# The middle rows of an expert gather written as loops on TensorE, VectorE and ScalarE

## The chip, the cores and the metric

The kernel runs on one core of one Trainium2 chip. The metric is device time in microseconds of one execution, lower is better, given as the median of several executions. A core has four computing engines that run their own instruction streams: TensorE (PE in the profile, its weight loads PEld), VectorE (DVE), ScalarE (ACT) and GpSimd (POOL); a fifth, SyncE (SP), here only starts transfers. They meet at semaphores. Sixteen DMA engines of the core move data between HBM and the on-chip memory, and also bring in the engines' instructions.

## The reference, cut to what matters

One decoder block on 256 tokens of width 1024, in float32: attention with its projections first, then a layer that picks experts by product keys. The part around the change is the last step of that layer. Each token has 8 heads with 16 chosen experts each, so 128 experts of a table of 16384, and

```python
a = jnp.einsum('cd,chkd->chk', hc, u_tab[ec])   # one dot product per token and expert
w = gc * jax.nn.gelu(a)                         # gc: softmax of the scores
return jnp.einsum('chk,chkd->cd', w, v_tab[ec]) # weighted sum of the experts' v rows
```

The table is random access: for each token and expert one row `u` and one row `v` of 1024 float32 each.

## The kernel before, in words

128 tokens lie on the 128 partitions, so the 256 tokens are two tiles of 128. A "row" of the gather (numbered n = 0 to 255, constant `ROWS`) is one expert of every token of one tile: a transfer of 128 x 2048 float32, 1 MB, `u` and `v` side by side (the tensor `peer_uv` is built that way). Rows 0 to 127 belong to tile 0, rows 128 to 255 to tile 1. Each row passes through four engines:

1. GpSimd starts an indirect DMA for it (L594) into one of up to 16 places. `plan_buffers` gives each row its place (`table[n]`: the name of the place, how many rows it held before, and which row held it last). The start waits until TensorE has added the row that held the place last (`s_added`), and until the experts' numbers `eid` are there.
2. VectorE waits for the landing (one semaphore for each place, `s_uv[name]`, 16 counts for each row) and forms the dot product in one pass over 128x1024 (L1016, in `dots`), into a column of `adot`.
3. ScalarE does two rows at a time (`weights_of`): gelu of two columns (L1294), a multiplication by the softmax weight for each (L1299, into `ew`), and for each a diagonal matrix `diag` (L1306, 128x128, from the identity). There are `ND` = 8 diagonals; a diagonal is free when the row eight before has been added. The last `ALONE` = 4 pairs are done row by row.
4. TensorE multiplies the diagonal with the `v` half of the row and accumulates in PSUM `ps_y` (L1620, in `add_rows`): two matmuls of 128x512, recorded as four.

The engines' streams are written out row by row in Python, so each row has instructions of its own, with constants in its waits. Between the rows other stages are laid at numbered pairs (`behind`, the table `SLOT`): on TensorE and ScalarE the queries of the later heads (L1590, L1600, L1264), on VectorE the choice of experts for the next heads. The last of these stages on VectorE and ScalarE stands behind pair 74 (rows 148 and 149). After row 127 and after row 255 VectorE takes the sum out of PSUM (`finish`, L1027 and L1029) and SyncE stores it. The last `SPLIT` = 2 rows fetch `u` and `v` in two transfers.

Of the kernel before, what the change touches and what calls it, by code (L numbers as in the profile page):

```python
# [10 lines left out]
ALU = mybir.AluOpType  # L11
ACT = mybir.ActivationFunctionType
AX_X = mybir.AxisListType.X

P = 128
# [3 lines left out]
HEADS = 8  # L19
TOPK = 16  # L20
# [7 lines left out]
ND = 8  # L28
# [35 lines left out]
PAIRS = TOPK // 2  # L64
# [4 lines left out]
ROWS = 2 * HEADS * TOPK  # L69

SPLIT = 2

ALONE = 4

GROUPS = [[(0, 1), (1, 1), (2, 2), (4, 2), (6, 2)], [(0, 2), (2, 2), (4, 2), (6, 2)]]

# [17 lines left out]
def plan_buffers():  # L94

    order, waiting = [], list(BUFFERS)
    fills, last, table = {}, {}, []
    for n in range(ROWS):
        while waiting and waiting[0][1] <= n:
            order.insert(0, waiting.pop(0)[0]) if n else order.append(waiting.pop(0)[0])  # L100
        name = order.pop(0)
        order.append(name)
        table.append((name, fills.get(name, 0), last.get(name)))
        fills[name] = fills.get(name, 0) + 1
        last[name] = n
    return table


def lay(behind, slot, stage):

    behind.setdefault(slot, []).append(stage)
# [61 lines left out]
def block_kernel(nc, x, small, b_ada, b_fgate, norm2_g, ada_t, in_t, up_t, out_t, peer_t, keys_t, peer_uv, out):  # L173
# [3 lines left out]
    HALF = D // 2  # L177
    NG = TILES * HEADS
# [12 lines left out]
    assert [chunk_no[key] % NW for key in (("up", 0), ("up", 1), ("out", 0), ("out", 1))] == [2, 3, 0, 1]  # L191

    table = plan_buffers()

    with ExitStack() as ctx:
        def sb(name, shape, dt=F32):
            return ctx.enter_context(nc.sbuf_tensor(name, shape, dt))

        def sem(name):
            return ctx.enter_context(nc.semaphore(name))  # L200
# [19 lines left out]
        diag = sb("diag", [P, ND, P])  # L220
# [9 lines left out]
        h2 = gates[:, 0, :, :].rearrange("p a n -> p (a n)").rearrange("p (t d) -> p t d", t=TILES)  # L230
# [44 lines left out]
        ident = sb("ident", [P, P])  # L275
        ones = sb("ones", [P, P])
        mask = sb("mask", [P, T])
# [14 lines left out]
        g_sb = sb("g_sb", [P, NG * TOPK])  # L292
        eid = sb("eid", [P, NG * TOPK], I32)
        late_id = sb("late_id", [P, 2, SPLIT], I32)

        adot = mask[:, 0:2 * TOPK]
        gel = mask[:, 2 * TOPK:3 * TOPK]
        ew = mask[:, 3 * TOPK:4 * TOPK]

        banks = [ctx.enter_context(nc.psum_tensor(f"bank{b}", [P, 512], F32)) for b in range(NB)]  # L300
        ps_y = ctx.enter_context(nc.psum_tensor("ps_y", [P, D], F32))
# [302 lines left out]
        def _(dve):  # L604
# [385 lines left out]
            behind = {}  # L990
# [16 lines left out]
            def run(slot):  # L1007
                for stage in behind.get(slot, ()):
                    stage()

            def dots(pair):

                for n in (2 * pair, 2 * pair + 1):
                    dve.wait_ge(s_uv[table[n][0]], 16 * (table[n][1] + 1))
                    at = n % (2 * TOPK)
                    dve.tensor_tensor_reduce(u_row(n), u_row(n), h2[:, n // P, :], 1.0, 0.0,  # L1016
                                             ALU.mult, ALU.add, adot[:, at:at + 1]).then_inc(s_dot, 1)

            def finish(t):

                for h in range(2):
                    if h == 0:
                        dve.wait_ge(s_half, t + 1)
                    else:
                        dve.wait_ge(s_added, (t + 1) * HEADS * TOPK)
                    cut = slice(h * HALF, (h + 1) * HALF)
                    dve.tensor_tensor(tmp[:, h, :], ps_y[:, cut], rows[:, 4, cut], ALU.mult).then_inc(s_ytaken, 1)  # L1027
                    dve.wait_ge(s_ytaken, 2 * t + h + 1)
                    dve.tensor_tensor(x_sb[:, t, cut], x_sb[:, t, cut], tmp[:, h, :], ALU.add).then_inc(s_yrow, 1)  # L1029
                dve.wait_ge(s_yrow, 2 * t + 2)  # L1030
# [18 lines left out]
                lay(first_behind, half, lambda half=half: out_part(1, half))  # L1049
            lay(first_behind, 1, lambda: norm2(1))  # L1050
            lay(behind, HEADS * PAIRS, lambda: finish(0))
            for pair in range(NG * PAIRS):
                dots(pair)
                for stage in first_behind.get(pair, ()):
                    stage()
                run(pair)
            finish(1)


        @block.scalar  # L1060
        def _(act):
# [23 lines left out]
            for k in range(KD):  # L1085
                key = ("xT", 1, k // 4)
                ins = act.activation(hT[:, k, P:2 * P], bank(key)[:, (k % 4) * P:(k % 4 + 1) * P],
                                     ACT.Identity, scale=a1[:, k:k + 1], bias=mod[:, k:k + 1])
# [194 lines left out]
                gt = g_sb[:, t * P + h * TOPK:t * P + (h + nh) * TOPK]  # L1283
                act.activation(gt, gt, ACT.Exp).then_inc(s_g1, 1)

            gelus = [0]

            def weights_of(rows_):

                first, count = rows_[0], len(rows_)  # L1290
                at = first % (2 * TOPK)
                some = slice(first % TOPK, first % TOPK + count)
                act.wait_ge(s_dot, first + count)
                act.activation(gel[:, some], adot[:, at:at + count], ACT.Gelu_apprx_tanh).then_inc(s_gelu, 1)  # L1294
                gelus[0] += 1
                act.wait_ge(s_gelu, gelus[0])
                for n in rows_:
                    c_ = n % TOPK
                    act.activation(ew[:, c_:c_ + 1], g_sb[:, n:n + 1], ACT.Copy,  # L1299
                                   scale=gel[:, c_:c_ + 1]).then_inc(s_ew, 1)  # L1300
                for n in rows_:
                    c_ = n % TOPK
                    act.wait_ge(s_ew, n + 1)
                    if n >= ND:
                        act.wait_ge(s_added, n - ND + 1)
                    act.activation(diag[:, n % ND, :], ident[:], ACT.Copy,  # L1306
                                   scale=ew[:, c_:c_ + 1]).then_inc(s_diag, 1)

            def expert_weights(pair):

                if pair >= NG * PAIRS - ALONE:
                    for n in (2 * pair, 2 * pair + 1):
                        weights_of((n,))
                else:
                    weights_of((2 * pair, 2 * pair + 1))

            behind = {}
            for t in range(TILES):
# [14 lines left out]
            def run(slot):  # L1333
                for stage in behind.get(slot, ()):
                    stage()
# [13 lines left out]
            for h in range(2):  # L1349
                to_tT(1, "mixT", h)  # L1350
            choice(0, 0)
            for pair in range(NG * PAIRS):
                expert_weights(pair)
                run(pair)


        @block.tensor
        def _(pe):
# [92 lines left out]
            for key in z_order(TILES):  # L1451
                if key == "f":
                    b = fill(key)
                    for k in range(KD):
                        ins = pe.matmul(b[0:HEADS, 0:T], wf[:, k, :], hT[:, k, :], start=(k == 0), stop=(k == KD - 1))
                    done(ins)
                elif key == "Fcol":
                    pe.wait_ge(s_F, 1)
                    b = fill(key)
                    for t in range(TILES):  # L1460
                        ins = pe.transpose(b[:, t * HEADS:(t + 1) * HEADS], fx[0:HEADS, 1, t * P:(t + 1) * P],
                                           ident[0:HEADS, 0:HEADS])
# [3 lines left out]
                elif key[0] == "z":  # L1466
                    c_, t = key[1:]
# [136 lines left out]
            behind = {}  # L1604
# [6 lines left out]
            def add_rows(pair):  # L1611

                for n in (2 * pair, 2 * pair + 1):
                    first, last = n % P == 0, n % P == P - 1
                    pe.wait_ge(s_diag, n + 1)
                    if n >= ROWS - SPLIT:
                        pe.wait_ge(s_late_v[n - ROWS + SPLIT], 16)
                    for h in range(2):
                        cut = slice(h * HALF, (h + 1) * HALF)
                        ins = pe.matmul(ps_y[:, cut], diag[:, n % ND, :], v_row(n)[:, cut], start=first, stop=last)  # L1620
                        if h == 0 and last:
                            ins.then_inc(s_half, 1)
                    ins.then_inc(s_added, 1)

            attention()
            for n in range(3):
# [20 lines left out]
            for n in range(2):  # L1647
                out_part(1, n)
            ada_row(GATE2[1])
            for pair in range(NG * PAIRS):  # L1650
                for stage in behind.get(pair, ()):
                    stage()
                if pair == HEADS * PAIRS:
                    pe.wait_ge(s_ytaken, 2)
                add_rows(pair)
# [50 lines left out]
```

## Time and profile before

| | |
|---|---|
| median of 3 executions | 900.75 us (900.59 to 900.79) |
| the profiled execution | 900.84 us, of which its span 899.0 us |
| PE busy | 779.8 us (87% of the span) |
| DVE busy | 613.0 us (68%) |
| ACT busy | 346.6 us (39%) |
| POOL busy | 291.1 us (32%) |
| DMA | 336.70 MB, mean 375 GB/s |

The span is what the profiler sees of the program, from its first to its last record; the 1.84 us beside it lie outside. The gather begins at 236 us of the span. "Busy" of an engine counts instructions that compute. A chain of waits, further below, follows the work that ended last back through whatever released it.

### The profile page before, as it was taken

To read this page: it belongs to the slowest core of one execution; us is meant where nothing else is said; L and a number is where in the kernel's file an instruction comes from. 1 tells how busy PE (TensorE), PEld (TensorE's weight loads), DVE (VectorE), ACT (ScalarE), POOL (GpSimd) and SP (SyncE) were. 2 spreads that over 40 slices of the span, in tenths; PEclk is the share of its full clock that TensorE was granted. 3 is DMA by queue.
4 is the path that set the end of the run, shared out by engine and by line. 5 is a ranking of instruction groups with operands and counts; after the bars stand their busy time and mean duration, and the time that the engine had idled before them with its cause. 6 is when DMAs were issued, how large, how long until landed. Compare 5 with 4: busy or idle time off the path is not lost.

```text
span 899.0 us, 8440 instructions
## 1 busy us (share of the span) xinstructions
PE 779.8 (87%) x2526; PEld 420.1 (47%) x2526; DVE 613.0 (68%) x1420; ACT 346.6 (39%) x1027; POOL 291.1 (32%) x279
## 2 busy tenths in 40 slices
PE   4999999999999999999997888787777777777777
PEld 2377877667556556565652333333323232223232
DVE  6788798964587967748669788668744444444445
ACT  3458687862244342423423232322322222222222
POOL 4000000000244454553546344453443434333320
PEclk9999999999999999999998888898899999999999
DMA  9978454689499999999999999999999999999995
GB/s 371 425 268 296 160 208 195 236 337 397 150 387 422 390 423 420 411 421 421 421 421 421 421 422 420 422 422 420 422 421 422 421 423 420 421 423 422 421 422 217
DMA packets 44100, 336.70 MB, mean 375 GB/s; under 512 B 4884, under 2 KB 5012, under 8 KB 7320
## 3 DMA queue, kind: packets, MB, share of 16 engines
q0 software_dynamic: 37152, 268.45, 72.1%
q1 hardware_dynamic: 6888, 67.72, 19.1%
q8 instruction: 20, 0.33, 0.1%
q14 instruction: 24, 0.20, 0.1%
q10 hardware_dynamic: 16, 0.00, 0.0%
HBM read 335.11 MB, written 1.05 MB: 374 GB/s over the span
## 4 chain that ended last, share of the span: by engine, by line
PE 49%; DMA 35%; DVE 10%; ACT 3%; issue 2%; POOL 1%; SPq 0%; DVEq 0%; POOLq 0%; ACTq 0%
DMA ring<-in_peer_uv,eid 26%; PE ps_y L1620 22%; DMA rows<-in_peer_uv,eid 6%; PE bank L1590 6%; PE bank L1556 3%; DVE ring L1016 3%; PE bank L1431 2%; PE bank L1433 2%; PE bank L1432 2%; DMA ring<-in_ada_t 2%; PE bank L1571 2%; PE ps_y L1431 1%; PE ps_y L1433 1%; PE ps_y L1432 1%; PE bank L1476 1%
## 5 line engine op out<-in xcount | busy, mean ns | idle before, releaser
L1620 PE MATMUL ps_y<-ring,diag 128*128 128x512 f32 x572 | 282.0, 634 | 57.2 <-ACT diag L1306 57.2
L594 POOL DMA_INDIRECT ring<-in_peer_uv,eid x142 | 159.0, 1119 | 421.5 <-DVE eid L922 225.0
L1016 DVE CUSTOM_DVE_ANT_0 ring<-ring,gates 128x1024 f32<-128x1024 f32 x143 | 173.3, 1225 | 102.3 <-DMA ring<-in_peer_uv,eid 101.5
L1620 PEld LDWEIGHTS ps_y<-ring,diag 128*128 128x128 f32 x572 | 111.5, 201 | 208.7 <-issue 122.2
L1294 ACT ACTIVATE mask<-mask 128x2 f32<-128x2 f32 (+1 forms) x132 | 26.7, 203 | 374.3 <-DVE mask L1016 374.1
L1306 ACT ACTIVATE diag<-ident,mask 128x128 f32<-128x128 f32 x256 | 87.3, 387 | 0.3
L1620 PE MATMUL ps_y<-rows,diag 128*128 128x512 f32 x136 | 61.8, 597 | 7.6 <-ACT diag L1306 7.6
L1299 ACT ACTIVATE mask<-g_sb,mask 128x1 f32<-128x1 f32 x256 | 61.9, 287 | 4.3
L1016 DVE CUSTOM_DVE_ANT_0 rows<-rows,gates 128x1024 f32<-128x1024 f32 x34 | 41.3, 1224 | 31.7 <-DMA rows<-in_peer_uv,eid 31.6
L651 DVE TENSOR_TENSOR w_lo<-ring,w_hi 128x512 fp32r<-128x512 f32 x76 | 50.8, 686 | 11.0 <-PE bank L1433 9.4
L1111 ACT ACTIVATE w_hi<-ring 128x512 fp32r<-128x512 f32 x76 | 45.6, 626 | 24.5 <-PE bank L1433 23.9
L636 DVE SCALAR_TENSOR_TENSOR rows<-ring,silu,rows 128x512 f32<-128x512 f32 x64 | 47.7, 749 | 3.3 <-DMA ring<-in_ada_t 2.2
L1620 PE MATMUL ps_y<-kz,diag 128*128 128x512 f32 x88 | 40.1, 598 | 5.6 <-ACT diag L1306 5.6
L1620 PEld LDWEIGHTS ps_y<-rows,diag 128*128 128x128 f32 x136 | 25.2, 190 | 41.9 <-issue 27.0
L594 POOL DMA_INDIRECT rows<-in_peer_uv,eid x34 | 35.5, 1043 | 26.7 <-PE ps_y L1620 21.1
L1620 PE MATMUL ps_y<-gates,diag 128*128 128x512 f32 x72 | 34.6, 602 | 7.7 <-ACT diag L1306 7.7
L1016 DVE CUSTOM_DVE_ANT_0 kz<-kz,gates 128x1024 f32<-128x1024 f32 x22 | 26.7, 1224 | 18.8 <-DMA kz<-in_peer_uv,eid 18.8
L1431 PE MATMUL bank<-w_hi,hT_hi 128*128 128x512 f32 x88 | 36.1, 410 | 0.0
L1433 PE MATMUL bank<-w_lo,hT_hi 128*128 128x512 f32 x88 | 34.3, 390 | 0.0
L1432 PE MATMUL bank<-w_hi,hT_lo 128*128 128x512 f32 x88 | 34.3, 390 | 0.0
L594 POOL DMA_INDIRECT kz<-in_peer_uv,eid x22 | 22.7, 1032 | 32.7 <-PE ps_y L1620 19.2
L1620 PE MATMUL ps_y<-spare,diag 128*128 128x512 f32 x52 | 25.2, 606 | 8.9 <-ACT diag L1306 7.6
(229 smaller groups left out, 1191.2 us busy)
## 6 DMA issues: line engine op xcount, KB each, us to landing
ring<-in_ada_t SPq DMA_DIRECT2D x11, 2048.0 KB, 9.8
ring<-in_in_t SPq DMA_DIRECT2D x10, 2048.0 KB, 10.5
ring<-in_up_t SPq DMA_DIRECT2D x2, 2048.0 KB, 7.7
ring<-in_out_t SPq DMA_DIRECT2D x2, 2048.0 KB, 10.8
ring<-in_peer_uv,eid POOLq DMA_INDIRECT x142, 28.6
x_sb<-in_x SPq DMA_DIRECT2D x2, 1024.0 KB, 10.1
ring<-in_ada_t SPq DMA_DIRECT2D x2, 1024.0 KB, 21.4
kz<-in_peer_t SPq DMA_DIRECT2D x1, 2048.0 KB, 19.2
```

Of the source, the lines that this page charges most:

```text
L594: pool.indirect_dma_start(uv_row(n), None, peer_uv, bass.IndirectOffsetOnAxis(ap=eid[:, n:n + 1], axis=0)).then_inc(s_uv[name], 16)
L636: ins = dve.scalar_tensor_tensor(out=acc, in0=w, scalar=silu[:, k:k + 1], in1=acc, op0=ALU.mult, op1=ALU.add)
L651: dve.tensor_tensor(w_lo[:, j % NLO, :], w, w_hi[:, j % NHI, :].bitcast(F32), ALU.subtract).then_inc(s_w_lo, 1)
L1016: dve.tensor_tensor_reduce(u_row(n), u_row(n), h2[:, n // P, :], 1.0, 0.0, ALU.mult, ALU.add, adot[:, at:at + 1]).then_inc(s_dot, 1)
L1111: act.activation(w_hi[:, j % NHI, :], ring[:, no % NW, k, :], ACT.Copy).then_inc(s_w_hi, 1)
L1299: act.activation(ew[:, c_:c_ + 1], g_sb[:, n:n + 1], ACT.Copy, scale=gel[:, c_:c_ + 1]).then_inc(s_ew, 1)
L1306: act.activation(diag[:, n % ND, :], ident[:], ACT.Copy, scale=ew[:, c_:c_ + 1]).then_inc(s_diag, 1)
L1431: pe.matmul(spot, hT_hi[:, k, at], hi, start=(k == 0), stop=False)
L1432: pe.matmul(spot, hT_lo[:, k, at], hi, start=False, stop=False)
L1433: ins = pe.matmul(spot, hT_hi[:, k, at], lo, start=False, stop=(k == KD - 1))
L1590: ins = pe.matmul(b[:, j * P:(j + 1) * P], peer_block(m // 2, k)[:, at:at + P], tT[:, t, k, :], start=(k == 0), stop=(k == KD - 1))
L1620: ins = pe.matmul(ps_y[:, cut], diag[:, n % ND, :], v_row(n)[:, cut], start=first, stop=last)
```

## The change

Three stretches of rows become loops with 16 rows to an iteration: on TensorE rows 129 to 240 (`PE_LOOP`, seven iterations), on VectorE and ScalarE rows 150 to 245 (`LATE_LOOP`, six iterations). By then all 16 places are in use, so that the place of a row repeats every 16 rows, and no other stage is laid between the rows. The loop's register holds the row number; the waits in the body compare with that register plus a constant, and the softmax weight is read at an address taken from it. The head of each loop is placed at slot 0 of a block of 256 instruction slots (`head_slot`), and the code ahead is followed by a branch to it. All other rows stay written out. GpSimd's stream is untouched.

Besides, on ScalarE, `weights_of` waits for free diagonals once for each pair and not once for each row: the wait, for the later of the two rows, stands now ahead of the last `ew` of the pair, and neither `diag` waits for TensorE. `adot` has 16 columns in place of 32, and `s_gelu` counts rows, not pairs.

```diff
+CYCLE = 16
+PE_LOOP = (129, 241)
+LATE_LOOP = (150, 246)
...
-        adot = mask[:, 0:2 * TOPK]
+        adot = mask[:, 0:TOPK]
...
+            def dot(n, landed):
+
+                dve.wait_ge(s_uv[table[n][0]], landed)
+                at = n % TOPK
+                dve.tensor_tensor_reduce(u_row(n), u_row(n), h2[:, n // P, :], 1.0, 0.0,
+                                         ALU.mult, ALU.add, adot[:, at:at + 1]).then_inc(s_dot, 1)
...
-            for pair in range(NG * PAIRS):
+            assert max(behind) < LATE_LOOP[0] // 2
+            for pair in range(LATE_LOOP[0] // 2):
                 dots(pair)
...
+            with nc.Fori(LATE_LOOP[0], LATE_LOOP[1] - CYCLE + 1, CYCLE, engines=[dve.engine], head_slot={dve.engine: 0}) as row:
+                for n in range(LATE_LOOP[0], LATE_LOOP[0] + CYCLE):
+                    dot(n, row + (16 * (table[n][1] + 1) - LATE_LOOP[0]))
+            for pair in range(LATE_LOOP[1] // 2, NG * PAIRS):
+                dots(pair)
...
+            def weights_of(first, count, row):
+
+                at = first % TOPK
                 some = slice(first % TOPK, first % TOPK + count)
-                act.wait_ge(s_dot, first + count)
-                act.activation(gel[:, some], adot[:, at:at + count], ACT.Gelu_apprx_tanh).then_inc(s_gelu, 1)
-                gelus[0] += 1
-                act.wait_ge(s_gelu, gelus[0])
-                for n in rows_:
-                    c_ = n % TOPK
-                    act.activation(ew[:, c_:c_ + 1], g_sb[:, n:n + 1], ACT.Copy,
+                act.wait_ge(s_dot, row + count)
+                act.activation(gel[:, some], adot[:, at:at + count], ACT.Gelu_apprx_tanh).then_inc(s_gelu, count)
+                act.wait_ge(s_gelu, row + count)
+                for r in range(count):
+                    c_ = first % TOPK + r
+                    if r == count - 1 and first >= ND:
+                        act.wait_ge(s_added, row + (count - ND))
+                    act.activation(ew[:, c_:c_ + 1], g_sb[:, bass.ds(row + r, 1)], ACT.Copy,
                                    scale=gel[:, c_:c_ + 1]).then_inc(s_ew, 1)
-                for n in rows_:
-                    c_ = n % TOPK
-                    act.wait_ge(s_ew, n + 1)
-                    if n >= ND:
-                        act.wait_ge(s_added, n - ND + 1)
-                    act.activation(diag[:, n % ND, :], ident[:], ACT.Copy,
+                for r in range(count):
+                    c_ = first % TOPK + r
+                    act.wait_ge(s_ew, row + (r + 1))
+                    act.activation(diag[:, (first + r) % ND, :], ident[:], ACT.Copy,
                                    scale=ew[:, c_:c_ + 1]).then_inc(s_diag, 1)
...
+            with nc.Fori(LATE_LOOP[0], LATE_LOOP[1] - CYCLE + 1, CYCLE, engines=[act.engine], head_slot={act.engine: 0}) as row:
+                for r in range(0, CYCLE, 2):
+                    weights_of(LATE_LOOP[0] + r, 2, row + r)
...
+            with nc.Fori(PE_LOOP[0], PE_LOOP[1] - CYCLE + 1, CYCLE, engines=[pe.engine], head_slot={pe.engine: 0}) as row:
+                for r in range(CYCLE):
+                    add_row(PE_LOOP[0] + r, row + (r + 1))
+            for n in range(PE_LOOP[1], ROWS):
+                add_row(n, n + 1)
```

On VectorE, at row 150 (behind the last choice of experts), the stream before reads as follows; each `ISA` pair is one row, the dot product and the reading of its sum:

```order
L1001 TENSOR_SCALAR late_id<-eid 128x2
L1016 ISA ring,mask<-ring,gates 128x1024 [waits uv_landed_R3a]
L1016 ISA mask 128x1
L1016 ISA ring,mask<-ring,gates 128x1024 [waits uv_landed_R3b]
L1016 ISA mask 128x1
L1016 ISA kz,mask<-kz,gates 128x1024 [waits uv_landed_Ka]
L1016 ISA mask 128x1
```

and at the same place in the changed kernel:

```order
L1010 TENSOR_SCALAR late_id<-eid 128x2
L1071 ISA
L1071 UNCONDITIONAL_BRANCH
L1071 ISA
L1024 ISA ring,mask<-ring,gates 128x1024 [waits uv_landed_R3a]
L1024 ISA mask 128x1
L1024 ISA ring,mask<-ring,gates 128x1024 [waits uv_landed_R3b]
L1024 ISA mask 128x1
L1022 REGISTER_ALU
L1024 ISA kz,mask<-kz,gates 128x1024 [waits uv_landed_Ka]
L1024 ISA mask 128x1
```

The rows' own instructions are the same; a branch leads to the loop's head, register arithmetic stands between some rows (four `REGISTER_ALU` in the 16 rows), and the body ends in one addition and a `COMPARE_AND_BRANCH`: 39 instructions in all. Ten rows and the end of the kernel, 25 more, follow the loop.

On ScalarE, one pair of rows in the middle of the stretch, before:

```order
L1294 ACTIVATE mask<-mask 128x2 [waits dot_ready]
L1299 ACTIVATE mask<-g_sb,mask 128x1 [waits gelu_ready]
L1299 ACTIVATE mask<-g_sb,mask 128x1
L1306 ACTIVATE diag<-ident,mask 128x128 [waits v_row_added,expert_weights_ready] x2
```

and the entry and first pair of the loop in the changed kernel:

```order
L1371 UNCONDITIONAL_BRANCH
L1371 ISA
L1310 ACT_TABLE_LOAD [waits dot_ready]
L1310 ACTIVATE mask<-mask 128x2
L1316 ISA [waits gelu_ready]
L1316 ACTIVATE mask<-g_sb,mask 128x1
L1315 REGISTER_ALU
L1316 ISA [waits v_row_added]
L1316 ACTIVATE mask<-g_sb,mask 128x1
L1321 ACTIVATE diag<-ident,mask 128x128 [waits expert_weights_ready] x2
```

The wait for `v_row_added` has moved from the diagonals to the step ahead of the second `ew`; `ISA` here is register arithmetic. A load of the function table now stands inside the body, behind its head, so that each of the six iterations has one.

## Rows read from the trace of the kernel before

**Rows 1.** The page: busy tenths and GB/s in 40 slices of the span.

```profile
PE   4999999999999999999997888787777777777777
...
GB/s 371 425 268 296 160 208 195 236 337 397 150 387 422 390 423 420 411 421 421 421 421 421 421 422 420 422 422 420 422 421 422 421 423 420 421 423 422 421 422 217
```

**Rows 2.** The chain that ended last, in order of time: start, us, what.

```profile
847.19 1.23 DVE ring L1016
849.51 2.00 PE ps_y L1620 x4
851.77 0.94 POOL extra L594
853.49 33.44 DMA ring<-in_peer_uv,eid
886.95 1.23 DVE ring L1016
889.23 4.57 PE ps_y L1620 x10
...
895.88 0.69 DVE x_sb L1029
```

**Rows 3.** DMA issues in the window 236 to 238.5 us: count, us to landing.

```profile
ring<-in_peer_uv,eid POOLq DMA_INDIRECT x2, 6.6
```

**Rows 4.** Busy time of each engine in two windows, with clock, DMA share, GB/s.

```profile
400.00:460.00 60.00, 59.95 (x262) 36.60 (x260) 43.12 (x114) 20.55 (x70) 21.92 (x19) 1.00 1.01 421
...
820.00:860.00 40.00, 29.82 (x66) 11.50 (x65) 19.98 (x33) 10.15 (x40) 15.29 (x17) 1.00 1.01 421
```

**Rows 5.** The page's groups of ScalarE's weights and diagonals: busy, mean ns, idle before.

```profile
L1306 ACT ACTIVATE diag<-ident,mask 128x128 f32<-128x128 f32 x256 | 87.3, 387 | 0.3
L1299 ACT ACTIVATE mask<-g_sb,mask 128x1 f32<-128x1 f32 x256 | 61.9, 287 | 4.3
```

**Rows 6.** Groups of ScalarE from 340 to 460 us: a function table load.

```profile
L1294 ACT ACT_TABLE_LOAD x2 | 2.6, 1283 | 0.0
```

**Rows 7.** Timeline from 744 to 751 us, one pair on ScalarE and TensorE.

```profile
744.14 3.70 PE L1620 MATMUL ps_y<-ring,diag 128*128 128x512 f32 x8 [1.27 <-ACT diag L1306]
...
748.05 0.20 ACT L1294 ACTIVATE mask<-mask 128x2 f32<-128x2 f32 x1 [3.67 <-DVE mask L1016]
748.28 0.48 ACT L1299 ACTIVATE mask<-g_sb,mask 128x1 f32<-128x1 f32 x2
```

**Rows 8.** The page's instruction queues: packets, MB, share of the DMA engines.

```profile
q8 instruction: 20, 0.33, 0.1%
q14 instruction: 24, 0.20, 0.1%
```

**Rows 9.** Instruction packets: at 625 us; at 750 and, word for word, 837; at 778.

```profile
q14 instruction: 1, 0.01, 2.1%
...
q14 instruction: 1, 0.01, 2.0%
...
q8 instruction: 1, 0.02, 6.7%
```

**Rows 10.** VectorE's timeline at those times: dot products and what they waited for.

```profile
624.07 1.23 DVE L1016 CUSTOM_DVE_ANT_0 rows<-rows,gates 128x1024 f32<-128x1024 f32 x1 [0.23 <-DMA rows<-in_peer_uv,eid]
627.53 1.23 DVE L1016 CUSTOM_DVE_ANT_0 rows<-rows,gates 128x1024 f32<-128x1024 f32 x1 [2.22 <-DMA rows<-in_peer_uv,eid]
...
749.27 1.23 DVE L1016 CUSTOM_DVE_ANT_0 ring<-ring,gates 128x1024 f32<-128x1024 f32 x1 [1.25 <-DMA ring<-in_peer_uv,eid]
752.72 1.22 DVE L1016 CUSTOM_DVE_ANT_0 ring<-ring,gates 128x1024 f32<-128x1024 f32 x1 [2.22 <-DMA ring<-in_peer_uv,eid]
...
777.60 1.23 DVE L1016 CUSTOM_DVE_ANT_0 ring<-ring,gates 128x1024 f32<-128x1024 f32 x1 [1.25 <-DMA ring<-in_peer_uv,eid]
780.07 1.23 DVE L1016 CUSTOM_DVE_ANT_0 ring<-ring,gates 128x1024 f32<-128x1024 f32 x1 [1.25 <-DMA ring<-in_peer_uv,eid]
...
837.24 1.23 DVE L1016 CUSTOM_DVE_ANT_0 kz<-kz,gates 128x1024 f32<-128x1024 f32 x1 [1.25 <-DMA kz<-in_peer_uv,eid]
839.73 1.23 DVE L1016 CUSTOM_DVE_ANT_0 gates<-gates 128x1024 f32<-128x1024 f32 x1 [1.25 <-DMA gates<-in_peer_uv,eid]
```

More of the change, by code:

```diff
@@ L193, in block_kernel @@
     table = plan_buffers()
+    for first, end in (PE_LOOP, LATE_LOOP):
+        assert all(table[n][0] == table[n + CYCLE][0] and table[n][1] + 1 == table[n + CYCLE][1]
+                   for n in range(first, end - CYCLE))
+        assert (end - first) % CYCLE == 0 and P < first and end <= ROWS - 2 * ALONE
+    assert CYCLE % ND == 0 and CYCLE == TOPK
     with ExitStack() as ctx:
@@ L1009, in run @@
                     stage()
+            def dot(n, landed):
[3 more added lines that the diff above has]
+                                         ALU.mult, ALU.add, adot[:, at:at + 1]).then_inc(s_dot, 1)
             def dots(pair):
                 for n in (2 * pair, 2 * pair + 1):
[L1014 to L1017, printed above, removed]
+                    dot(n, 16 * (table[n][1] + 1))
             def finish(t):
@@ L1284, in choice @@
                 act.activation(gt, gt, ACT.Exp).then_inc(s_g1, 1)
[L1286 to L1291, printed above, removed]
+            def weights_of(first, count, row):
+                at = first % TOPK
                 some = slice(first % TOPK, first % TOPK + count)
-                act.wait_ge(s_dot, first + count)
-                act.activation(gel[:, some], adot[:, at:at + count], ACT.Gelu_apprx_tanh).then_inc(s_gelu, 1)
-                gelus[0] += 1
-                act.wait_ge(s_gelu, gelus[0])
-                for n in rows_:
-                    c_ = n % TOPK
-                    act.activation(ew[:, c_:c_ + 1], g_sb[:, n:n + 1], ACT.Copy,
-                                   scale=gel[:, c_:c_ + 1]).then_inc(s_ew, 1)
-                for n in rows_:
-                    c_ = n % TOPK
-                    act.wait_ge(s_ew, n + 1)
-                    if n >= ND:
-                        act.wait_ge(s_added, n - ND + 1)
-                    act.activation(diag[:, n % ND, :], ident[:], ACT.Copy,
+                act.wait_ge(s_dot, row + count)
[6 more added lines that the diff above has]
+                    act.activation(ew[:, c_:c_ + 1], g_sb[:, bass.ds(row + r, 1)], ACT.Copy,
+                                   scale=gel[:, c_:c_ + 1]).then_inc(s_ew, 1)
+                for r in range(count):
+                    c_ = first % TOPK + r
+                    act.wait_ge(s_ew, row + (r + 1))
+                    act.activation(diag[:, (first + r) % ND, :], ident[:], ACT.Copy,
                                    scale=ew[:, c_:c_ + 1]).then_inc(s_diag, 1)
@@ L1312, in expert_weights @@
                     for n in (2 * pair, 2 * pair + 1):
-                        weights_of((n,))
+                        weights_of(n, 1, n)
                 else:
-                    weights_of((2 * pair, 2 * pair + 1))
+                    weights_of(2 * pair, 2, 2 * pair)
             behind = {}
@@ L1351, in _ @@
             choice(0, 0)
-            for pair in range(NG * PAIRS):
+            assert max(behind) < LATE_LOOP[0] // 2
+            for pair in range(LATE_LOOP[0] // 2):
                 expert_weights(pair)
                 run(pair)
+            with nc.Fori(LATE_LOOP[0], LATE_LOOP[1] - CYCLE + 1, CYCLE, engines=[act.engine], head_slot={act.engine: 0}) as row:
+                for r in range(0, CYCLE, 2):
+                    weights_of(LATE_LOOP[0] + r, 2, row + r)
+            for pair in range(LATE_LOOP[1] // 2, NG * PAIRS):
+                expert_weights(pair)
         @block.tensor
@@ L1609, in _, with add_row @@
                         lay(behind, slot, lambda t=t, m=m: queries(t, m))
[L1611 to L1623, printed above, removed]
+            def add_row(n, weighted):
+                first, last = n % P == 0, n % P == P - 1
+                pe.wait_ge(s_diag, weighted)
+                if n >= ROWS - SPLIT:
+                    pe.wait_ge(s_late_v[n - ROWS + SPLIT], 16)
+                for h in range(2):
+                    cut = slice(h * HALF, (h + 1) * HALF)
+                    ins = pe.matmul(ps_y[:, cut], diag[:, n % ND, :], v_row(n)[:, cut], start=first, stop=last)
+                    if h == 0 and last:
+                        ins.then_inc(s_half, 1)
+                ins.then_inc(s_added, 1)
             attention()
@@ L1649, in _ @@
             ada_row(GATE2[1])
[L1650 to L1653, printed above, removed]
-                    pe.wait_ge(s_ytaken, 2)
-                add_rows(pair)
+            assert max(behind) < PE_LOOP[0] // 2
+            for n in range(PE_LOOP[0]):
+                if n % 2 == 0:
+                    for stage in behind.get(n // 2, ()):
+                        stage()
+                if n == P:
+                    pe.wait_ge(s_ytaken, 2)
+                add_row(n, n + 1)
[3 more added lines that the diff above has]
+            for n in range(PE_LOOP[1], ROWS):
+                add_row(n, n + 1)
 _INS = ["x", "small", "b_ada", "b_fgate", "norm2_g", "ada_t", "in_t", "up_t", "out_t", "peer_t", "keys_t", "peer_uv"]
```

## The prediction, made before the changed kernel ran

> **What bounds the kernel now.** I read the slices first. From the 13th slice on (about 270 us) the transfers stand at 420 GB/s or close to it and stay there to the end, while TensorE falls from 9 tenths to 7 [rows 1]. So the gather looks bound by transfers, but TensorE at 9 tenths in the slices up to 460 us must be looked at apart. The windows do that: from 400 to 460 us TensorE is busy for 59.95 of 60 us and the DMA engines move 421 GB/s at the same time; from 820 to 860 us TensorE is busy for 29.82 of 40, VectorE for 19.98, ScalarE for 10.15, and the transfers still run at 421 GB/s [rows 4]. In the first of these stretches two things are nearly level; in the second, where the loops will be, only the transfers are full. A row is 128 x 2048 x 4 bytes = 1.049 MB, so at 421 GB/s one row takes 2.49 us. VectorE's timeline has the same step: its dot products start 2.49 us apart (837.24, 839.73) and each waits 1.25 us for a landing [rows 10]. From 752.72 us to the last such wait at 886.95 us there are 134.23 us; that is 54 steps of 2.486 us [rows 2, 10].
>
> The chain of waits tells how much slack stands behind that step. It goes round: a row's dot product, TensorE's matmuls, GpSimd's start of the next transfer into the freed place, 33.44 us until that lands, the next dot product; one round takes 886.95 - 847.19 = 39.76 us, which is 16 places x 2.485 us [rows 2]. Most of the 33.44 us is queueing: the first two rows of the gather, sent into a queue that was almost empty, took 6.6 us [rows 3]. So about 33.4 - 6.6 = 26.8 us, more than ten rows, can be lost between landing and reissue before a DMA engine runs dry. This is the number against which I set every delay that the change can bring.
>
> The end hangs on the last full row: dot product at 886.95 us, then diagonals and matmuls from 889.23 to 893.80, the sum taken out, the last of it at 895.88 + 0.69 us [rows 2]. None of this code is in a loop.
>
> **Removed.** No arithmetic, no byte of data and no transfer of data goes away. What goes is instruction bytes. The page has 20 packets of 0.33 MB in one instruction queue and 24 of 0.20 MB in the other, 0.1% of the DMA engines' time each [rows 8]. Spread evenly, all 0.53 MB would be 1.3 us at 421 GB/s; the loops save only a part of it. But it is not spread evenly, and here the trace was a surprise. At 625 and at 750 us there is a packet of the second queue, and just there VectorE's rows land late: 624.07 to 627.53 and 749.27 to 752.72, 3.46 and 3.45 us in place of 2.49, and the lost time is never made good, since from then on the step is 2.486 again [rows 9, 10]. At 837 us there is another packet of the same queue, and at 778 us a bigger one of the other queue, and the rows beside them keep their step: 837.24 to 839.73 is 2.49 us, 777.60 to 780.07 is 2.47 us [rows 9, 10]. I read this so: a row has landed when the slowest of 16 DMA engines has done its share; a packet of instructions delays the one engine that carries it by 0.96 us; if that is the engine that is already last, everything after is 0.96 us later, and if not, nothing is. The ones that count are 125 us apart. Between 627.53 and 749.27 VectorE passes 50 rows with two instructions each; what remains of the stretch is the end of the last choice of experts. At 837 us no such stage has just run. So I take the costly packets to be VectorE's own instructions, and the cheap ones ScalarE's and TensorE's.
>
> Now count VectorE's fetches in both kernels from row 150 on. Before: one, at 750 us; behind it are 57 rows or about 114 instructions, fewer than the stretch between the last two fetches held, and none follows. [...] One for one: 0 us. This is the main term, and I choose it over the gain of 0.96 us that "VectorE's code is shorter" suggests.
>
> TensorE and ScalarE lose some fetches, two or three each. By the rows at 778 and 837 us they cost nothing [rows 9, 10]; the bound is that one in place of VectorE's is -0.96 us.
>
> **Added.** Register additions, a branch for each 16 rows on each of three engines, on ScalarE a table load of 1.283 us for each iteration [rows 6]. The trace of before has no back edge of a loop, so I bound it: below by nothing, above by what the engine can lose. Per row of 2.486 us VectorE is free for about 1.25 us [rows 10]; TensorE waits 1.27 us for each pair of rows and needs 3.70 us for it, out of 4.97 [rows 7]; ScalarE is idle for 3.67 us ahead of each pair [rows 7]. The table load comes once in 8 pairs and fits into a single such gap. A single delay of some microseconds at a back edge is covered by the 26.8 us of queue, and TensorE makes up 1.27 us with each pair. All of it: 0 us, with the transfers as the cover. Without that cover a table load would cost 6 x 1.283 = 7.7 us.
>
> [...]
>
> **Moved.** ScalarE's wait for a free diagonal now asks, for the first row of a pair, for one more added row, and asks about 0.4 us sooner. Behind it on ScalarE stand both diagonals and the copies of the queries, for which TensorE waits. Does it bind? Before, the diagonals waited 0.3 us in total in 256 instructions and the weights 4.3 us [rows 5]: TensorE is never close to eight rows behind. In the middle of the loops the weights of a pair are made at 748.28, and TensorE has just ended the previous pair at 744.14 + 3.70 = 747.84 [rows 7]. So 0 us; the bound is 0.3 us gained, and for the loss the same mean wait on a few pairs, some 1 us, in a stretch that is covered too. The 16 columns of `adot` add no wait.
>
> **Sum.** Profiled execution 900.84 us, plus 0, 0, 0 and 0; the profiled one stands 0.09 us above the median of 900.75 us. Predicted: 900.75 us.
>
> **Rivals.**
> 1. *An extra fetch of VectorE at the entry* (the loop's head is aligned to 256 slots and may lie two blocks on): one more packet on the engine that is last, +0.96 us, 901.7 us. Speaks for it: VectorE's fetches come about every 128 instructions (50 rows of two and the stage between), and the alignment is to twice that. Within 0.2%. Chance 0.10.
> 2. *VectorE's fetch falls away with nothing in its place*, -0.96 us, 899.8 us. It needs the entry not to fetch ahead. Chance 0.06. Also within 0.2%.
> 3. *Slower: each taken back edge on VectorE fetches again.* The loop has five taken edges. If each brings in the block behind, that is 5 x 0.96 = 4.8 us, 905.6 us; with two blocks for each 9.6 us, 910.4 us. It decides from two extra fetches on (1.8 us is 0.2%). [...] Against: the target is in the block that is being run. Chance 0.08.
> 4. *Slower: waits on registers make TensorE the bound.* It has 4.97 - 3.70 = 1.27 us a pair to spare. If each row cost 1.0 us more (the sequencer held up, weights no longer loaded under the matmul before), a row would take 2.85 us, 0.36 more than the transfers, for 112 rows 41 us, 941 us. It decides from 0.63 us a row. Against: one register addition a row is little beside two matmuls. Chance 0.04.
> 5. *Faster by more than 0.2%: the fetches of all three engines count*, as the slots in which they fall may move them to the last DMA engine: three of them gone, 2.9 us, 897.9 us. Against: the rows at 778 and 837 us. Chance 0.06.
>
> **The numbers.** A measurement of this kernel can tell about 0.2%, 1.8 us, from no change. The forecast of no change has 0.66; with rivals 1 and 2, 0.82 lies between 899.4 and 902.6 us, my range. Faster 0.06, same 0.82, slower 0.12.
>
> **What would show it.** Right: the step of VectorE's dot products stays 2.486 us through the loops; a late landing of about 0.96 us at some 630 us beside the one at 627.5, and none at 750; GpSimd's transfers still take above 25 us to land in the loops; idle time ahead of L1321 stays near zero; fewer packets in both instruction queues. Wrong: a step of 3.4 us every 40 us (rival 3), a TensorE that is busy or stalled through the whole window from 600 to 860 us (rival 4), or a last landing that is more than 1.8 us from 886.95 us.

## The result, and the profile after

The changed kernel takes 902.76 us (median of 12 executions, 901.0 to 904.29) against 900.19 us of the kernel before in the same runs (899.29 to 900.91). The ratio is 1.0029, with a 95% interval of 1.0021 to 1.0036: slower by 2.6 us. The forecast was no change, 900.75 us in a range of 899.4 to 902.6, with a chance of 0.12 for slower. The profiled execution has a span of 900.8 us, 1.8 us above that of before. (The one of before is among its slower ones, 900.84 us against a median of 900.19, so the two traces show less than the 2.6 us of the medians.)

The first question is where in the span the 1.8 us arise. VectorE's dot products show it, since in the late part of the gather each waits for a landing. In VectorE's timeline of the changed kernel, row 149 (the last ahead of the loop) and row 253 (the last full one) read:

```profile
629.28 1.23 DVE L1024 CUSTOM_DVE_ANT_0 rows<-rows,gates 128x1024 f32<-128x1024 f32 x1 [2.20 <-DMA rows<-in_peer_uv,eid]
...
888.71 1.22 DVE L1024 CUSTOM_DVE_ANT_0 ring<-ring,gates 128x1024 f32<-128x1024 f32 x1 [1.22 <-DMA ring<-in_peer_uv,eid]
```

Before, these two stood at 627.53 and 886.95 us [rows 2, 10]. From one to the other it is 888.71 - 629.28 = 259.43 us now and was 259.42 us. The whole stretch with VectorE's and ScalarE's loops in it has kept its length to a hundredth of a microsecond, and the kernel is late by 1.75 us when it enters that stretch. The loss lies ahead of it, and ahead of TensorE's loop too, which begins at row 129: row 120 starts at 555.36 us now and started at 553.74, 1.62 us later.

The windows narrow it down. From 280 to 300 us, changed kernel (columns as in [rows 4]):

```profile
280.00:290.00 10.00, 7.25 (x39) 4.92 (x39) 5.32 (x10) 3.71 (x11) 6.25 (x5) 1.00 1.01 409
290.00:300.00 10.00, 9.97 (x43) 5.96 (x43) 7.54 (x37) 2.14 (x7) 3.75 (x4) 1.00 0.95 361
```

and the kernel before in the same windows:

```profile
280.00:290.00 10.00, 8.56 (x50) 6.20 (x50) 5.16 (x10) 2.92 (x11) 6.08 (x5) 1.00 1.01 419
290.00:300.00 10.00, 10.00 (x47) 6.17 (x46) 9.03 (x39) 3.02 (x11) 3.74 (x4) 1.00 1.00 400
```

TensorE is busy 1.3 us less in the first ten microseconds, and the transfers run at 361 in place of 400 GB/s in the next ten. The timeline of the changed kernel shows what TensorE waits for. These are rows 8 and 9 of the gather, which are written out and not in a loop:

```profile
279.51 0.08 DVE L1024 DVE_READ_ACCUMULATOR2_ANT mask<- 128x1 f32 x1
...
280.66 0.08 DVE L1024 DVE_READ_ACCUMULATOR2_ANT mask<- 128x1 f32 x1
...
280.82 1.28 ACT L1310 ACT_TABLE_LOAD   x1 [3.25 <-DVE mask L1024]
...
282.11 0.20 ACT L1310 ACTIVATE mask<-mask 128x2 f32<-128x2 f32 x1
282.35 0.48 ACT L1316 ACTIVATE mask<-g_sb,mask 128x1 f32<-128x1 f32 x2
282.73 0.68 ACT L1321 ACTIVATE diag<-ident,mask 128x128 f32<-128x128 f32 x2
...
283.17 3.70 PE L1640 MATMUL ps_y<-ring,diag 128*128 128x512 f32 x8 [2.75 <-ACT diag L1321]
...
293.62 0.94 POOL L603 DMA_INDIRECT ring<-in_peer_uv,eid  x1 [5.54 <-PE ps_y L1640]
```

The kernel before at that place:

```profile
277.37 1.28 ACT L1294 ACT_TABLE_LOAD   x1
...
280.61 0.20 ACT L1294 ACTIVATE mask<-mask 128x2 f32<-128x2 f32 x1 [1.96 <-DVE mask L1016]
...
281.67 3.70 PE L1620 MATMUL ps_y<-ring,diag 128*128 128x512 f32 x8 [1.41 <-ACT diag L1306]
...
292.12 0.93 POOL L594 DMA_INDIRECT ring<-in_peer_uv,eid  x1 [4.82 <-PE ps_y L1620]
```

The load of the gelu table ran at 277.37 us, while ScalarE had nothing to do but wait for the dot products. Now it starts at 280.82, behind that wait, and the gelu follows at 282.11 in place of 280.61. TensorE waits 2.75 us in place of 1.41, and a transfer that GpSimd issued at 292.12 is issued at 293.62. The queue of transfers is short here. Of those that the kernel before issued between 280 and 290 us, the window's view says:

```profile
ring<-in_peer_uv,eid POOLq DMA_INDIRECT x5, 8.7
```

A median of 8.7 us to landing is little above the 6.6 us of a queue that was almost empty [rows 3], and far from the 33.44 us late in the gather [rows 2].

The order of ScalarE's instructions says why. At these rows, before:

```order
L1294 ACT_TABLE_LOAD
L1294 ACTIVATE mask<-mask 128x2 [waits dot_ready]
```

and changed:

```order
L1310 ACT_TABLE_LOAD [waits dot_ready]
L1310 ACTIVATE mask<-mask 128x2
```

The gelu of a pair now adds 2 to its semaphore (`then_inc(s_gelu, count)`), so that the count is in rows, as the loop's register is. In the built program a gelu that adds 1 carries its wait for `dot_ready` itself; one that adds 2 does not, and the wait is an instruction of its own ahead of it. The number of instructions on the pages bears this out: 8440 before, 8564 when only the count of all 124 pairs of two rows is made 2 (first experiment below), and 8441 when that of one pair is. The table load is put right ahead of the gelu, and so ends up behind the wait. This holds for the written-out rows as for the loop.

As forecast, the page of the changed kernel has fewer instruction packets than the 20 and 24 of before [rows 8]:

```profile
q8 instruction: 17, 0.28, 0.1%
q14 instruction: 22, 0.18, 0.1%
```

### The profile page after: what moved, and what is told of

It is laid out like the page before. It is cut to its first block, busy times and chain, and to the rows that moved or that the text cites. A ratio compares the mean times of both kernels' runs of the same rounds, so it can differ in the third digit from the quotient of the medians.

```text
span 900.8 us, 8677 instructions
## 1 busy us (share of the span) xinstructions
PE 773.9 (86%) x2526; PEld 417.7 (46%) x2526; DVE 613.5 (68%) x1420; ACT 351.9 (39%) x1032; POOL 294.2 (33%) x279
## 4 chain that ended last, share of the span: by engine, by line
PE 44%; DMA 36%; DVE 13%; ACT 4%; issue 2%; POOL 1%; ACTq 0%; SPq 0%; DVEq 0%; POOLq 0%
DMA ring<-in_peer_uv,eid 29%; PE ps_y L1640 17%; DMA rows<-in_peer_uv,eid 6%; PE bank L1611 4%; DVE ring L1024 4%; PE bank L1577 3%; PE bank L1452 2%; PE bank L1454 2%; PE bank L1453 2%; PE bank L1592 2%; PE ps_y L1452 1%; PE ps_y L1454 1%; PE ps_y L1453 1%; PE ps_y L1416 1%; PE bank L1497 1%
## 5 line engine op out<-in xcount | busy, mean ns | idle before, releaser
L1640 PE MATMUL ps_y<-ring,diag 128*128 128x512 f32 x572 | 276.9, 624 | 66.7 <-ACT diag L1321 65.7
L1316 ACT ACTIVATE mask<-g_sb,mask 128x1 f32<-128x1 f32 (+1 forms) x256 | 61.9, 287 | 8.6
L1283 ACT ACTIVATE qp<-bank 128x256 f32<-128x256 f32 x16 | 6.1, 383 | 74.3 <-PE bank L1611 57.3
```

Source lines behind the costliest of these rows:

```text
L1316: act.activation(ew[:, c_:c_ + 1], g_sb[:, bass.ds(row + r, 1)], ACT.Copy, scale=gel[:, c_:c_ + 1]).then_inc(s_ew, 1)
```

## The experiments

Each was timed beside the kernel before on the same chip, and each ratio is to that kernel. In the expectations "T" is the theory just told, "L" that the loops are the cost, "M" that the merged wait is, and "F" the prediction's reading of the fetches.

### The count of 2 alone, without loops

```diff
-  ...Gelu_apprx_tanh).then_inc(s_gelu, 1)
-  gelus[0] += 1
+  ...Gelu_apprx_tanh).then_inc(s_gelu, count)
+  gelus[0] += count
```

> The kernel before, with one line changed: the gelu of a pair counts 2 on its semaphore in place of 1. No loop, no merged wait. In the changed kernel a count of 2 makes the wait for the dot products an instruction of its own, and the table load of 1.28 us stands behind it. Theory T (that load, late by the wait, is the cost, where the queue of transfers is 1 to 3 rows deep): slower by 2 to 3 us, 902.2 to 903.2, and the matmuls of the pair at 281 us start about 1.3 us later. Rival L (the loops cost it) and rival M (the merged wait costs it): no change, 900.2.

Measured: 901.88 us, ratio 1.0022 (1.0013 to 1.0031). The harm is there without a loop and without the merged wait, a little under the band that I gave. Its timeline repeats that of the changed kernel:

```profile
280.17 1.28 ACT L1294 ACT_TABLE_LOAD   x1 [3.25 <-DVE mask L1016]
...
282.52 3.70 PE L1620 MATMUL ps_y<-ring,diag 128*128 128x512 f32 x8 [2.76 <-ACT diag L1306]
```

### The changed kernel with the count of 1 in the written-out rows

```diff
+  if isinstance(row, int):
+      ...Gelu_apprx_tanh).then_inc(s_gelu, 1)
+      gelus[0] += 1
+      act.wait_ge(s_gelu, gelus[0])
+  else:
+      ...Gelu_apprx_tanh).then_inc(s_gelu_loop, count)
+      act.wait_ge(s_gelu_loop, row + (count - LATE_LOOP[0]))
```

> The changed kernel with loops, merged wait and 16 columns, but the gelu of the written-out pairs counts 1 again (the loop has a semaphore of its own that counts 2). In the written-out rows the table load stands ahead of the wait again; in the loop it stays behind it. T: 900.2 us, within 0.7 of the kernel before. L and M: 902.8, as the changed kernel.

Measured: 900.5 us, ratio 1.0006 (0.9997 to 1.0015). All loops are in, with six table loads behind a wait inside ScalarE's, and four fifths of the harm are gone; the interval holds 1, so whether the last fifth is there at all can't be told.

### The merged wait alone

```diff
+  if n == rows_[-1] and first >= ND:
+      act.wait_ge(s_added, n - ND + 1)
   act.activation(ew[:, c_:c_ + 1], ...
...
   act.wait_ge(s_ew, n + 1)
-  if n >= ND:
-      act.wait_ge(s_added, n - ND + 1)
```

> The kernel before with the wait for free diagonals merged per pair, nothing else. T and L: 900.2 us, no change (the waits never bind). M: slower by 1 us or more.

Measured: 900.23 us, ratio 1.0003 (0.9994 to 1.0012). No change.

### One late table load, and all the others

Here the gelu adds 2 only where the condition holds, and the kernel is otherwise that of before. First `first == 8`, the pair at 281 us:

> The kernel before, the gelu counting 2 at a single pair (rows 8 and 9, at 281 us), so that only its table load stands behind the wait. If that one pair is the whole harm: as e1, +1.9 us, 901.9, with 1.3 us more idle time of TensorE at 281 us and fewer GB/s from 290 to 300 us. If the harm is spread over all the loads: 900.3 or less than +0.7.

Measured: 902.02 us, ratio 1.0024 (1.0014 to 1.0033). One table load at one pair of 128 costs as much as all of them. Its windows:

```profile
280.00:290.00 10.00, 7.44 (x43) 5.53 (x44) 4.79 (x10) 3.84 (x12) 4.78 (x4) 1.00 1.01 420
290.00:300.00 10.00, 9.97 (x44) 5.96 (x43) 8.14 (x37) 2.52 (x10) 3.75 (x4) 1.00 0.98 365
```

TensorE's 7.44 us and the 365 GB/s are close to the changed kernel's 7.25 and 361. Then the reverse, every pair but that one:

> The reverse: the gelu counts 2 at every pair but rows 8 and 9, so all other table loads stand behind the wait. If the one pair is the whole harm: 900.1, no change; TensorE is busy or the queue of transfers is long wherever the others stand. If it is spread: +1 us or more.

Measured: 900.13 us, ratio 1.0006 (0.9997 to 1.0015), and in the trace the gap is closed:

```profile
280.00:290.00 10.00, 8.86 (x50) 6.51 (x51) 4.60 (x10) 3.31 (x12) 5.83 (x4) 1.00 1.02 424
290.00:300.00 10.00, 10.00 (x49) 6.41 (x48) 9.59 (x39) 2.64 (x11) 3.74 (x4) 1.00 1.01 419
```

The interval leaves room for 1.3 us of harm from all the others together, but not for the 2.3 of the one.

### A second repair: the table loaded early

```diff
   act.activation(gt, gt, ACT.Exp).then_inc(s_g1, 1)
+  act.activation(gelu_of_one[:], ones[:, 0:1], ACT.Gelu_apprx_tanh)
```

in the changed kernel, where all counts stay 2:

> The changed kernel as it is (gelu counts 2, loops, merged wait), with a gelu of one column right behind the softmax's Exp, which loads the table there. A second repair of the same fault in another way. Theory T: back to the kernel before, 900.3 to 900.6 (e2 measured 0.5 above). Rival (the count of 2 itself, or the separate wait, is the cost, not the table load): 902.8.

Measured: 899.99 us, ratio 1.0003 (0.9994 to 1.0012). The count of 2 and the separate wait are still there at every pair, and one load (at 265 us) still stands behind its wait, and no loss can be told; the late load at 281 us is what costs. The same line in the kernel before:

> The kernel before with a gelu of one column right behind the softmax's Exp, so that the gelu table is loaded there and not behind the copies of queries and scores. In the kernel before the load stands on the path of a pair at 266, 317, 375 and 433 us, of which the first three fall where the queue of transfers is short. Theory T: the reverse of the harm, 0.5 to 2.5 us faster, 898 to 899.7. Rival (only the one pair at 281 us matters, or the time is set elsewhere): 900.2.

Measured: 900.01 us, ratio 0.9999 (0.9990 to 1.0008). The hoped-for gain of 0.5 to 2.5 us is not there, and my expectation was wrong. What fits is that TensorE is busy for 149.87 of the 150 us from 310 to 460 in the kernel before, so that an earlier gelu has nothing to give it; the load at 265 us did not move.

### More instructions on VectorE, and on ScalarE

These test the other reading on which the prediction rests, that a fetch of VectorE's instructions costs 0.96 us. Behind each dot product, or each diagonal, of rows 150 to 245 of the kernel before stand waits that are long satisfied:

```diff
+  if 150 <= n < 246:
+      for _ in range(4):
+          dve.wait_ge(s_const, 1)      # or act.wait_ge
```

Two of the four remain as instructions (the page has 8632 in place of 8440, two for each of 96 rows). VectorE:

> The kernel before with two more instructions a row on VectorE in rows 150 to 245, waits for a semaphore that has long been there: 192 more instructions, which put two more fetches of VectorE's instructions into the gather. Theory F (each such fetch delays the DMA engine that is last by 0.96 us, for good): +1.9 us, 902.1, with three late landings after 640 us in place of one. Rival (fetches cost nothing, the late landings have another cause): 900.2, the waits themselves are hidden, VectorE has 1.2 us to spare a row.

Measured: 902.02 us, ratio 1.0021 (1.0012 to 1.0030). Behind row 149 the timeline has three late landings in place of one, of which the first is:

```profile
702.97 1.23 DVE L1016 CUSTOM_DVE_ANT_0 ring<-ring,gates 128x1024 f32<-128x1024 f32 x1 [0.88 <-DMA ring<-in_peer_uv,eid]
706.39 1.22 DVE L1016 CUSTOM_DVE_ANT_0 rows<-rows,gates 128x1024 f32<-128x1024 f32 x1 [2.18 <-DMA rows<-in_peer_uv,eid]
```

and from row 149 to row 253 it takes 889.56 - 628.31 = 261.25 us, 1.83 us more than the 259.42 of before. The added waits themselves cost nothing: between the first and the second late landing the step stays 2.486 us (706.39 to 783.45 for 31 rows). The three late rows are 180, 212 and 244 (3.42, 3.44 and 3.46 us behind the row before), each 32 rows of four instructions, so 128 instructions, behind the last. ScalarE:

> The same 192 waits on ScalarE in rows 150 to 245 of the kernel before, two more fetches of ScalarE's instructions. Theory F says that these come over another DMA engine, which at the end of the kernel before is about 1.9 us ahead of the last: 0 to +0.1 us, 900.3. Rival (any fetch costs the same): +1.9 us, 902.1.

Measured: 900.26 us, ratio 1.0003 (0.9994 to 1.0012). Row 149 to row 253 take 887.00 - 627.46 = 259.54 us. Both kernels have 26 packets in the second instruction queue in place of 24, so the same bytes cost 1.8 us on one engine's behalf and 0.1 us on the other's. Windows of 2 us show the packets singly. With VectorE padded, those of this queue at 704, 784 and 864 us come with the three late landings and those at 748 and 838 with none; with ScalarE padded there are five between 700 and 890 us, and only the one at 750 comes with a late landing. The 1.9 us by which the expectation has the other DMA engine ahead, as much as two late landings of 0.96 us, are an estimate; no trace shows them.

### VectorE's loop head not placed

The repaired kernel of the second experiment, without `head_slot` on VectorE (in the built program an alignment to 256 slots ahead of the branch, which goes; the branch and the body of 39 instructions stay):

```diff
-  with nc.Fori(..., engines=[dve.engine], head_slot={dve.engine: 0}) as row:
+  with nc.Fori(..., engines=[dve.engine]) as row:
```

> The repaired changed kernel (gelu of written-out pairs counts 1) with the head of VectorE's loop not placed at a block's start. Body and tail are 64 instructions and should fit into the block in which the code ahead ends, so that no fetch follows 640 us. Theory F: 0.96 us under the repaired kernel with the head placed, 899.2. Rival (the number of VectorE's fetches does not matter): the same as the repaired one, 900.2.

Measured: 899.23 us, ratio 0.9992 (0.9983 to 1.0001). In the trace, rows 149 and 253:

```profile
626.07 1.23 DVE L1025 CUSTOM_DVE_ANT_0 rows<-rows,gates 128x1024 f32<-128x1024 f32 x1 [2.19 <-DMA rows<-in_peer_uv,eid]
...
884.62 1.23 DVE L1025 CUSTOM_DVE_ANT_0 ring<-ring,gates 128x1024 f32<-128x1024 f32 x1 [1.25 <-DMA ring<-in_peer_uv,eid]
```

258.55 us, 0.87 less than before, and the second instruction queue has 21 packets in place of 22. Once more, since the interval touches 1:

> The kernel of e6 once more, beside the kernel before, since its interval touched 1. Theory F: 0.9 us faster again, 0.9990, with no late landing after 640 us. Rival (the 0.85 us were chance): 1.000 to 1.001, as e2.

Measured: 899.37 us, ratio 0.9999 (0.9990 to 1.0008); the stretch takes 885.72 - 627.07 = 258.65 us, 0.77 less. The missing fetch is seen in both traces, 0.8 us each. The times of the whole kernel, 0.9992 and 0.9999 where I expected 0.9990 again, do not settle whether this beats the kernel before. Then all together, loops, count of 1, head not placed, table early:

> All together: loops, gelu of written-out pairs counts 1, VectorE's loop head not placed, gelu table early. If T and F both hold the gains add: 897 to 899 us. If neither, 900.2.

Measured: 899.37 us, ratio 0.9995 (0.9986 to 1.0004), short of the 897 to 899 for the two gains added up. The stretch takes 258.54 us, the third time without the fetch. No version here is clear of the kernel before on the fast side.

## Why the prediction was wrong, point by point

**What bounds the kernel.** Right for the stretch with the loops: the step stayed 2.49 us, GpSimd's transfers still took 33.3 us to land (below), and the loop's table loads were covered. Wrong as a picture of the whole gather. I took the 26.8 us of queue from the last part, less what a row takes in an almost empty queue [rows 2, 3], and looked at the early part in one window, 400 to 460 us [rows 4]. At 280 us the queue is short, 8.7 us to landing. From 283.2 to 308.9 us TensorE is busy for 25.67 of 25.70 us, so what it lost ahead of that it can't make up, and the places come back later. The slices had the sign: 390 GB/s in the one from 292 us on, between 422 and 423 [rows 1]; I called it close to 420. It is 367 in the changed kernel. The chain of waits of the changed kernel, late in the gather (start, us, what):

```profile
811.66 3.71 PE ps_y L1640 x8
815.63 33.33 DMA ring<-in_peer_uv,eid
```

**Removed.** Right. One fetch of VectorE for one: 259.43 against 259.42 us, no late landing at 750 us, and in its place one at the loop's entry, as forecast. The one fetch that I counted for the changed kernel, and with it this term of 0 us, was an estimate: no run shows what starts a fetch. What the runs showed is a late row 154 with the placed head, no late one without it, and in the changed kernel not one instruction packet of either queue from 642 us to the end. Row 154 in the changed kernel and before:

```profile
642.66 1.23 DVE L1024 CUSTOM_DVE_ANT_0 gates<-gates 128x1024 f32<-128x1024 f32 x1 [0.93 <-DMA gates<-in_peer_uv,eid]
...
639.96 1.23 DVE L1016 CUSTOM_DVE_ANT_0 gates<-gates 128x1024 f32<-128x1024 f32 x1 [0.62 <-DMA gates<-in_peer_uv,eid]
```

It comes 13.38 us after row 149 in place of 12.43, 0.95 more; without the placed head it is 12.43 again. I tied the costly fetches to VectorE from two pairs of rows; the padded kernels bear it out, 1.83 us for two fetches more on VectorE and 0.12 us for two on ScalarE. Rivals 1, 2 and 5 did not come; what rival 2 expected, one late landing fewer and a stretch 0.87 and 0.77 us shorter, came with the head not placed.

**Added.** The step that failed is this one, in its term for the table loads and in the cover that it gave them. "A table load of 1.283 us for each iteration", "the table load comes once in 8 pairs and fits into a single such gap", "All of it: 0 us" is true of the loop. Its six loads, one for each iteration, start at 639.51, 676.29, 716.06, 755.83, 795.59 and 835.37 us, and none at another pair of it. The second:

```profile
676.29 1.28 ACT L1310 ACT_TABLE_LOAD   x1 [3.57 <-DVE mask L1024]
...
681.27 0.20 ACT L1310 ACTIVATE mask<-mask 128x2 f32<-128x2 f32 x1 [2.30 <-DVE mask L1024]
...
686.23 0.20 ACT L1310 ACTIVATE mask<-mask 128x2 f32<-128x2 f32 x1 [3.58 <-DVE mask L1024]
```

The next pair's gelu waits 2.30 us in place of 3.58 and starts in step. I had the order of the loop's first pair before me, with `ACT_TABLE_LOAD [waits dot_ready]`, took it for a matter of the loop, and did not ask whether the loads in the written-out rows had moved as well. Each of them that follows a softmax's Exp had stood ahead of its wait and now stands behind it. At the pair of rows 8 and 9 that is 1.28 us on the path of TensorE, with nothing to hide it: the 26.8 us of queue that the sum took as its cover are not there. That the loads had moved could be read off the order of the instructions before any run.

**The unpriced edit.** The failure has a second root: "`s_gelu` counts rows, not pairs" is in my list of changes and has no term in the sum. It is that edit, a 1 that became a 2, that costs 1.9 to 2.3 us (ratios of 1.0022 at all pairs and 1.0024 at one).

**Loops and register waits** (rivals 3 and 4). Right that they cost nothing here. Behind row 154 no landing was late in VectorE's loop: from row 155 to row 253 the steps are 2.45 to 2.50 us. So none of its five taken back edges brought a fetch that cost time. TensorE's pair still takes 3.70 us, here in the middle of its loop:

```profile
707.27 3.70 PE L1640 MATMUL ps_y<-ring,diag 128*128 128x512 f32 x8 [1.26 <-ACT diag L1321]
```

TensorE waits 1.26 us, before 1.27 [rows 7]. On ScalarE the two `ISA` of a looped pair are register operations in the built program, with the waits for `gelu_ready` and `v_row_added`. In the trace the first `ew` of such a pair starts 0.32 us after its gelu (681.59 after 681.27 us), before 0.23 [rows 7]. For 48 pairs the 0.09 us more make 4.3 us, and by that the page's idle time ahead of the weights has grown, from 4.3 [rows 5] to 8.6 us; it is covered by the 3.58 us ahead of each gelu. The entry by a branch shows in the trace. The first dot product of VectorE's loop (row 150) starts behind 0.47 us in which the engine waited for nothing that the profile shows:

```profile
637.05 1.23 DVE L1024 CUSTOM_DVE_ANT_0 ring<-ring,gates 128x1024 f32<-128x1024 f32 x1 [0.47 <-issue]
```

Before, and without the placed head, it has no such gap, and in the kernel of the second experiment, with it, 0.54 us. The gap is covered, since four rows have landed already and VectorE runs through them without waiting, 1.14 to 1.15 us apart. What fills the 0.47 us stands in no view. On ScalarE the first table load of the loop starts at 639.51 us, 0.08 us after the sums that it waits for, so a stall at its entry, if there was one, lay inside that wait.

**Moved.** Right: the merged wait alone is 1.0003 (0.9994 to 1.0012), and on the page of the changed kernel the diagonals wait 0.3 us in total, as before [rows 5]:

```profile
L1321 ACT ACTIVATE diag<-ident,mask 128x128 f32<-128x128 f32 x256 | 87.3, 386 | 0.3
...
L1316 ACT ACTIVATE mask<-g_sb,mask 128x1 f32<-128x1 f32 (+1 forms) x256 | 61.9, 287 | 8.6
```

**The size.** 1.9 (first experiment) to 2.3 us (one late load) of the 2.6 us are that load. Counted from row 0, row 16 starts after 49.27 to 49.28 us in the three kernels with the late load and after 47.94 to 47.99 in the eleven without: 1.3 us, the load itself. At row 149 it is 378.60 to 378.61 us against 376.27 to 377.58, on average 1.9 us more. So 0.6 us are added between these rows, and where is only partly known: the DMA engines move 0.39 MB less between 290 and 300 us, an estimated 0.9 us at 421 GB/s. The repaired kernels stand at 1.0006 and 1.0003 with intervals that hold 1, and so does the one without loops and with all other loads late, at 1.0006. Whether some 0.3 to 0.5 us of the loops remain is open; the stretch with VectorE's and ScalarE's loops does not show them. My sign of being wrong, a last landing more than 1.8 us from 886.95, was not met at 888.71 us, 1.76 off; it was set by an execution of 900.84 us, 0.65 above the median of before.

## What to carry to other kernels

Price every edit, the bookkeeping too, and look at the order of *all* rows that share a changed line, not only those that the change is about: where the order shows an instruction on the other side of a wait, go through the trace for each such place and ask what covers it there. Slack is local: the same 1.28 us cost nothing at the six places in the loop, where transfers take 33 us to land, and 2 us at one place where they take 8.7. In a stretch bound by transfers, compare the time between two landings at its ends; it told here in one subtraction that VectorE's and ScalarE's loops were innocent.

## What the runs showed of the hardware that I had not expected

- A gelu that adds 2 to its semaphore had its wait split off in the built program, so the table load of 1.28 us came to stand behind it; adding 1 kept the load ahead.
- Instruction fetches are visible in a stretch bound by transfers, and of the two engines tried, those of one: two more for VectorE lengthened it by 1.83 us, two more for ScalarE by 0.12 us, one fewer for VectorE shortened it by 0.87 and 0.77 us. Which DMA engine carries a packet stands in no trace, so that VectorE's delay the one that is last stays a reading.
- Loops with 16 rows an iteration, waits on registers and branches on three engines cost 0.01 us over the 104 rows from 149 to 253, in a stretch where each of the engines had time to spare (VectorE waits 1.25 us a row, TensorE 1.26 and ScalarE 3.58 us a pair). A branch to a placed head on VectorE went with 0.47 to 0.54 us of standing still, which was covered.
